# A hybrid decoder trunk on one core: the diagonal of the HGRN scores from a rounded product and ones, instead of eight fp32 chunk products

### Which function is being tuned?

```python
qf = jax.nn.silu(q) * (HGRN_DK ** -0.5)
kf = -jnp.expm1(logf)
...
decay = jnp.where(causal, jnp.exp(jnp.where(causal, diff, 0.0)), 0.0)
attn = jnp.einsum("bhid,bhijd,bhjd->bhij", qc, decay, kc)
o = o_inter + jnp.einsum("bhij,bhje->bhie", attn, vc)
```

### What was edited?

For each head VectorE multiplies k and q, 128x1024, into `hg_qpf` (free at that time). ScalarE copies the product into `kq_hi`, rounded to fp32r; VectorE subtracts and has `kq_lo`. TensorE multiplies both with a 128x128 matrix of ones, so that every row of xb holds the sums over the channels, in four matmuls of 128x512. L1183 stays as it is: it multiplies with the identity, chunk by chunk.

```diff
+        kq_hi, kq_lo = (at(f"kq_{x}", ARENA + i * ROW, [P, T], F32R)[:] for x, i in (("hi", names.index("state")), ("lo", names.index("qpf"))))
...
+            def diagonal(h):
+
+                pe.wait_ge(kq_split, h)
+                for n in range(2):
+                    cols = slice(n * HALF, (n + 1) * HALF)
+                    nc.tensor.matmul(xb[:, cols], ones[:], kq_hi[:, cols], start=True, stop=False)
+                    mm = nc.tensor.matmul(xb[:, cols], ones[:], kq_lo[:, cols], start=False, stop=True)
+                mm.then_inc(diag_done, 1)
...
                 half_of(0, 0)
-                if first(h):
-                    half_of(0, 1).then_inc(mm_done, 1)
-                pe.wait_ge(evac[1], m + 1)
+                half_of(0, 1).then_inc(mm_done, 1)
                 if not first(h):
                     pe.wait_ge(oc_done, h)
-                per_chunk(NCH, lambda c, ch: nc.tensor.matmul(
-                    xb[:, ch], hg["k"][:, ch], hg["q"][:, ch], start=True, stop=True)).then_inc(diag_done, 1)
+                diagonal(h + 1)
                 if first(h):
                     take(m + 1, 1)
                     quarter_of(1, 0, 0)
                     level(h, 1)
                 else:
-                    half_of(0, 1).then_inc(mm_done, 1)
                     level(h, 1)
                     take(m + 1, 1)
                     quarter_of(1, 0, 0)
...
                 dve.wait_ge(evac[1], m + 1)
+                dve.wait_ge(ylru_stored, 16 * KB // 2)
+                mul(hg["qpf"][:], k[:], q[:]).then_inc(kq_ready, 1)
                 queries(h, 1, last)
                 last = widen(h, 1)
-                dve.wait_ge(ylru_stored, 16 * KB // 2)
+                dve.wait_ge(kq_hi_done, h + 1)
+                low(kq_lo, hg["qpf"][:], kq_hi).then_inc(kq_split, 1)
                 queries(h, 2, last)
...
                 if not first(h):
                     output_norm(h)
+                act.wait_ge(ylru_stored, 16 * KB // 2)
+                act.wait_ge(kq_ready, h + 1)
+                copy(kq_hi, hg["qpf"][:]).then_inc(kq_hi_done, 1)
                 act.wait_ge(mm_done, 2 * m + 3)
```

More of the change, by code:

```diff
@@ L355, in build @@
             sem(s) for s in ("out_done", "osq_done", "osq_hi_done", "osq_split", "oc_done", "hstat_done", "hrt_done", "hy_ready", "hy_stored", "hy_free"))
+        kq_ready, kq_hi_done, kq_split = (sem(s) for s in ("kq_ready", "kq_hi_done", "kq_split"))
         gate_stored = sems("gate_stored")
```

### What did one profiled run look like?

One profiled execution on the slowest core, in us unless ns is written; L12 is line 12 of the kernel. 1 busy time (PEld: TensorE's weight loads), 2 busy tenths in 40 slices (PEclk: granted clock), 3 DMA queues, 4 the chain that ended last, 5 costly groups with the idle time before them and its releaser, 6 DMA issues.

```text
span 2515.5 us, 31289 instructions
## 1 busy us (share of the span) xinstructions
PE 2483.0 (99%) x11554; PEld 2059.0 (82%) x11554; DVE 1539.8 (61%) x1648; ACT 585.3 (23%) x791; POOL 1239.4 (49%) x953
## 2 busy tenths in 40 slices
PE   8999999999999999999999999999999999999998
PEld 5788888888888888888778787788778888888887
DVE  6895577688888777699677746652871231622223
ACT  4110444422222222111121214243431110111011
POOL 0433333322322223333687677745776666766664
PEclk9999999999999999999999999999999999999999
DMA  7222121211111113233654344422533232433233
GB/s 272 92 75 84 59 84 58 74 40 45 42 48 43 42 55 113 103 139 125 250 210 135 126 149 159 170 99 68 176 109 97 95 100 92 161 99 99 94 100 118
DMA packets 85973, 270.14 MB, mean 107 GB/s; under 512 B 7952, under 2 KB 11280, under 8 KB 84880
## 3 DMA queue, kind: packets, MB, share of 16 engines
q1 hardware_dynamic: 73936, 246.13, 29.2%
q10 hardware_dynamic: 11968, 23.07, 2.6%
HBM read 224.60 MB, written 44.56 MB: 107 GB/s over the span
## 4 chain that ended last, share of the span: by engine, by line
PE 87%; DVE 5%; issue 3%; POOL 2%; ACT 2%; DMA 1%; SPq 0%; ACTq 0%; POOLq 0%; DVEq 0%
PE ps L392 26%; PE ps L394 26%; PE ps L393 26%; PE xb L533 2%; PE ps L446 1%; DVE macc L824 1%; PE ps L456 1%; POOL w_lo L2052 1%; DMA w_raw<-wall 1%; POOL w_hi L2050 1%; PE xb L556 1%; PE xb L604 1%; PE xb L559 0%; PE xa L547 0%; DVE yb_lo L812 0%
## 5 line engine op out<-in xcount | busy, mean ns | idle before, releaser
L2052 POOL TENSOR_TENSOR w_lo<-w_raw,w_hi 128x1024 fp32r<-128x1024 f32 x308 | 781.0, 2536 | 25.7
L2049 POOL TENSOR_TENSOR small<-small 128x1 f32<-128x1 f32 x308 | 92.6, 301 | 1188.2 <-PE ps L394 1000.6
L392 PE MATMUL ps<-h_hi,w_hi 128*128 128x512 f32 x1408 | 556.6, 395 | 0.2 <-DVE hg_zc L1151 0.2
L394 PE MATMUL ps<-h_hi,w_lo 128*128 128x512 f32 x1408 | 548.7, 390 | 0.0
L393 PE MATMUL ps<-h_lo,w_hi 128*128 128x512 f32 x1408 | 548.4, 390 | 0.0
L392 PE MATMUL ps<-yb_hi,w_hi 128*128 128x512 f32 x1024 | 403.4, 394 | 10.1 <-DVE yb_lo L812 6.3
L393 PE MATMUL ps<-yb_lo,w_hi 128*128 128x512 f32 x1024 | 399.6, 390 | 0.0
L394 PE MATMUL ps<-yb_hi,w_lo 128*128 128x512 f32 x1024 | 399.4, 390 | 0.0
L2050 POOL TENSOR_SCALAR w_hi<-w_raw 128x1024 fp32r<-128x1024 f32 x308 | 347.6, 1129 | 0.0
L394 PEld LDWEIGHTS ps<-h_hi,w_lo 128*128 128x128 f32 x1408 | 264.3, 188 | 56.0
L392 PEld LDWEIGHTS ps<-h_hi,w_hi 128*128 128x128 f32 x1408 | 264.6, 188 | 53.3 <-issue 1.2
(11 more groups left out here) (287 smaller groups left out, 2991.8 us busy)
## 6 DMA issues: line engine op xcount, KB each, us to landing
w_raw<-wall SPq DMA_DIRECT2D x312, 512.0 KB, 3.5
gst<-gate_d SPq DMA_DIRECT2D x24, 512.0 KB, 4.4
w_kv<-wall SPq DMA_DIRECT2D x16, 512.0 KB, 4.7
x_d<-xx ACTq DMA_DIRECT2D x16, 512.0 KB, 3.0
gate_d<-sigb SPq DMA_DIRECT2D x12, 512.0 KB, 2.6
gate_d<-gbuf SPq DMA_DIRECT2D x12, 512.0 KB, 2.8
xs_xa<-x_d ACTq DMA_DIRECT2D x12, 512.0 KB, 5.3
x_sb<-xT SPq DMA_DIRECT2D x2, 2048.0 KB, 15.3
```

The costliest lines, as they stand in the source:

```text
L392: nc.tensor.matmul(out, wh, xh, start=start, stop=False)
L394: return nc.tensor.matmul(out, wl, xh, start=False, stop=stop)
L2049: nc.gpsimd.tensor_tensor(small[:, 13:14], small[:, 12:13], small[:, 12:13], ALU.add)
L2052: nc.gpsimd.tensor_tensor(w_lo[:, u], w_raw[:, u], w_hi[:, u].bitcast(F32), ALU.subtract).then_inc(w_split, 1)
```

### How long did it take before?

| | us |
|---|---|
| median of three runs | 2512.85 |
| lowest and highest | 2511.82, 2519.8 |
| profiled execution, its own time | 2517.36 |
| its span, from the first to the last instruction | 2515.5 |
| TensorE busy (PE) | 2483.0 |
| VectorE busy (DVE) | 1539.8 |
| GpSimd busy (POOL) | 1239.4 |
| ScalarE busy (ACT) | 585.3 |

### Faster or slower?

Change in run time: +0.39%.

| | before | after |
|---|---|---|
| median of 18 runs each, us | 2510.49 | 2519.59 |
| lowest and highest, us | 2509.11, 2519.8 | 2518.07, 2527.2 |
| profiled execution, span, us | 2515.5 | 2519.6 |
| ratio, 95% interval | | 1.0039 (1.0031 to 1.0046) |

A forecast was written before the change was run, and what follows sets the result against it. The prediction took TensorE's own work to bound the heads. 7 x 0.75 us plus 0.7 for head 0 made 5.95 us, taking the three-run median 2512.85 to 2518.8 (+0.24%, "same"), with a range from 2511 to 2526.

The forecast's parts named there:

- Work removed and added on TensorE, 0.86 us a head: Diagonal on TensorE: eight fp32 chunk products removed, 1.79 us, four ones matmuls added, 0.93; net 0.86 us less a head.
- The move takes away level 1's cover, 0.75 us a head: Heads 1 to 7: half tile now precedes the diagonal, so level 1 waits for VectorE's L1183; 0.75 us a head lost.
- VectorE and the product finish level: Before L1183, heads 1 to 7: VectorE could start at 613.2, when TensorE's diagonal product is there, taken as 613.19.
- Cover for the new chain ahead of the diagonal in heads 1 to 7: Low part ready at 608.4, TensorE asks at 612.07: 3.6 us of cover, so the new wait costs nothing.
- Level 7 with 0.13 of cover left: At level 7 VectorE's cover ahead of TensorE shrinks from 1.64 to 0.13 us, counted as zero.
- VectorE's lag of 2.26 us: Behind L1183 in head 1, VectorE was forecast 2.26 us later than before, TensorE only 0.75.
- rival 2: VectorE becomes late for level 7 or L1183 in each head, under GpSimd's split; 7.4 us more, 2526.2; 20 in 100.
- Head 0, 0.7 us: Head 0: level 1 keeps its cover, but TensorE waits before the diagonal for the low part; loss 0.66, say 0.7 us.
- rival 3: Head 0's low part keeps GpSimd waiting; its split holds the next two VectorE operations; 2.2 us more, 2521.0; 10 in 100.
- rival 4: TensorE's stands of 1.55 us lower its clock, granted clock under 1.00; 7 x 2.5 us more, 2536; 3 in 100.
- The sum: All eight heads: 7 x 0.75 + 0.7 = 5.95 us slower, 2518.8, +0.24%, called "same", on its slow side.
- The forecast's own range: Time if the forecast case holds: 2515.5 to 2521.5, from 0.45 to 1.05 us a head, head 0 from -0.9 to 1.

The follow-up runs named there:

- The faster version: Changed kernel with head 0's old diagonal; heads 1 to 7: diagonal between second half tile's quarters, two output-norm operations and store later; 2505.14 us, 0.9972 to before.
- The order alone: Kernel before, fp32 diagonal products kept; in heads 1 to 7 the second half tile goes ahead of the diagonal; 2521.87 us, ratio 1.0050 to before.
- the kernel with the quarter behind the diagonal: Changed kernel; in heads 1 to 7 the last tile's first quarter goes between diagonal and level 1; 2522.65 us, ratio 1.0055 to before.

### Why was the prediction right, and where it was short?

- *Work removed and added on TensorE, 0.86 us a head*: right. The faster version, without waits, gets 0.81 of it.
- *The move takes away level 1's cover, 0.75 us a head*: right, 0.76 measured. Its parts were each a little off and the sum came out by luck to the hundredth: from VectorE's end to TensorE's start 616.19 + 1.23 to 617.47 is 0.05, not 0.14; the first block after the stand is 0.11 longer than its like (1.16 against 1.05), not 0.06. These two make 0.16 where 0.20 was put; the other 0.05 are hundredths spread over the rest of the head. The order alone, on the kernel before, makes the same wait.
- *VectorE and the product finish level*: right, and it deserved more weight. It means that the obvious repair, either one, gives nothing.
- *Cover for the new chain ahead of the diagonal in heads 1 to 7*: right; no wait for kq_lo there.
- *Level 7 with 0.13 of cover left*: that no wait comes was right, the cover was mis-sized. In the changed kernel TensorE is at level 7 of head 2 at 700.36, and VectorE is done at 698.87 + 0.71 = 699.58, 0.78 of cover.

```profile
694.85 2.76 DVE L834 TENSOR_TENSOR hg_f<-hg_f 128x512 f32<-128x512 f32 x1
...
698.87 0.71 DVE L1118 COPY_PREDICATED hg_attn<-lvmask,xb 128x512 f32<-128x512 uint8 x1
...
700.36 1.05 PE L535 MATMUL xb<-hg_qp,hg_kp 128*128 128x128 f32 x8
```

VectorE's lag of 2.26 us had shrunk on the way: GpSimd's second split, moved less than VectorE's work, fell on an earlier place in it, as the argument against rival 2 had said, and held one operation by about 2 us and the one ahead of it by 0.2, where before it held two, for 1.57 and 2.77 us.
- *Head 0, 0.7 us*: this term was mis-sized. The wait before the diagonal was right (0.70 at level 1). The step that failed stopped at level 1: it did not ask, as it had for heads 1 to 7, which level VectorE would be late for next. It was late at 516.23, for level 6, with a split ahead of the copy. Measured 2.40, confirmed by the kernel with head 0 as before. That is rival 2's mechanism, in one head out of eight. Of rival 3 the sign did not come, level 1 at 500 or later (it came at 498.39), but its mechanism did in part. In the changed kernel GpSimd's first, one-element operation stands 1.22 us beside the low part, and the split behind it holds two operations of VectorE:

```profile
493.39 1.22 POOL L2062 TENSOR_TENSOR small<-small 128x1 f32<-128x1 f32 x1 [7.57 <-PE ps L396]
...
495.08 1.53 DVE L834 TENSOR_TENSOR hg_qp<-hg_q,hg_f 128x512 f32<-128x512 f32 x1
...
497.78 1.63 DVE L834 TENSOR_TENSOR hg_b<-hg_b,hg_f 128x512 f32<-128x512 f32 x1
```

Before, the first of VectorE's two took 0.68 us and the second 1.37. It is part of how VectorE came to be late for level 6, but the low part was not needed for it, as the kernel with the rounded part alone shows.
- *The clock*: it stayed at 1.00 through all seven stands; rival 4 did not come.
- *The sum*: 5.95 forecast, 7.7 in the heads' traces, 9.1 between the medians (9.0 between the lowest runs). The forecast's own range, 2515.5 to 2521.5, is by its terms 2515.1 to 2521.2; nothing hangs on it. With head 0 at its right size the forecast would have been 7.65 us, 0.30%, on the line between same and slower. The last 1.4 us stay open. After 970 us the changed kernel waits 6.4 us for GpSimd's w_lo where the one with the order alone waits 4.9, but the kernel with head 0 as before also waits 6.4 and shows no such excess. A wait for pt_lo is 1.5 us in the changed kernel and 0.6 in both of these, so 0.9 us may be there; these are single executions, and nothing shows why. The interval of the ratio is 7.8 to 11.5 us, so that 7.7 lies just at its edge.

### What carries over to other kernels?

When a piece of work is moved, ask what it used to cover: half a tile in front of a small product is nothing, behind it it was 5.4 us of cover for the engine that reads the product. When two engines reach a joint step at the same moment, an experiment on one of them shows nothing; lift both, and the saving that the change had all along appears (1.0039 became 0.997). And follow a delay on a helper engine past the first step that it reaches, in every iteration with another order too: the first, unrolled head cost 2.4 us, as much as three of the others.

### What I had not expected of the hardware

An engine that comes earlier can end up later. In the kernel with the quarter behind the diagonal TensorE ended a tile earlier, so GpSimd's split started earlier against VectorE's work and held two operations (1.56 and 2.78 us instead of 0.69 each) that level 6 still needed; a head became 0.46 us longer than in the changed kernel, though a wait of 1.3 us had been removed. The Trainium skill ("SBUF — State Buffer", Who interferes with whom) has it that issue order decides who blocks. The rows agree: w_lo stands at 693.28, the operation of 2.78 us at 693.77, and that one ends 0.55 us behind w_lo. That the holder keeps the ports for the whole instruction, as the prediction cites it, the page says of Vector instructions in the two-port modes; here the rows show it of a GpSimd instruction that holds a Vector instruction with two SBUF inputs.
